# Weight slots assigned by the order in which they come free, norm steps spread over three quarters of the up product, and weights stored slab by slab

**Profile.** How to read it: one execution, slowest core, us unless ns; L and a number is a source line. 1 busy time by engine, 2 the same in 40 slices (tenths; PEclk the granted TensorE clock), 3 DMA queues, 4 the chain that set the end, 5 groups by cost and what they waited for, 6 DMA issues and landing times.

```text
span 3959.2 us, 62422 instructions; the slowest of 8 cores (3890.1 to 3959.2 us)
## 1 busy us (share of the span) xinstructions
PE 3612.3 (91%) x20695; PEld 2031.9 (51%) x20825; DVE 2221.8 (56%) x4134; ACT 1301.7 (33%) x2617; POOL 321.3 (8%) x374
## 2 busy tenths in 40 slices
PE   6999999978999999998889999988879999999996
PEld 3555554535455565454545555544544555654462
DVE  4545745455575574555565755555547485554553
ACT  3343441403234334132332443423223344332231
POOL 0000000000000000001000000000100000000010
PEclk8899999999999999999999999999989999999998
DMA  8679898969778999797989799969897988997895
GB/s 166 102 118 180 159 164 143 173 95 195 108 147 140 166 179 171 117 192 103 165 128 170 134 163 181 174 101 171 127 152 125 159 140 147 194 165 109 158 164 108
DMA packets 550599, 589.08 MB, mean 149 GB/s; under 512 B 140068, under 2 KB 500948, under 8 KB 550224
## 3 DMA queue, kind: packets, MB, share of 16 engines
q0 software_dynamic: 371232, 379.15, 66.0%
q1 hardware_dynamic: 179056, 205.94, 21.1%
HBM read 858.38 MB, written 75.49 MB: 236 GB/s over the span
## 4 chain that ended last, share of the span: by engine, by line
PE 65%; DMA 16%; DVE 9%; issue 7%; SPq 1%; ACT 1%; DVEq 1%; POOL 0%; POOLq 0%; ACTq 0%
PE ps L851 18%; PE ps L686 16%; PE ps L813 9%; PE ps L842 6%; DMA wslot<-w_up 4%; DMA hT<-htok 4%; PE ps L833 4%; DMA wslot<-w_down 4%; PE ps L775 3%; DMA wslot<-w_bb 3%; PE ps L823 3%; PE ps L763 2%; PE ps L783 2%; DMA wslot<-w_in 1%; SPq L1694 1%
## 5 line engine op out<-in xcount | busy, mean ns | idle before, releaser
L851 PE MATMUL ps<-hT,wslot 128*128 128x384 bf16 (+1 forms) x6144 | 963.9, 320 | 36.2 <-DMA wslot<-w_up 36.2
L851 PEld LDWEIGHTS ps<-hT,wslot 128*128 128x128 bf16 x6144 | 603.9, 99 | 387.9 <-issue 48.5
L686 PE MATMUL ps<-wslot,R 128*128 128x512 bf16 x2657 | 613.4, 389 | 61.7 <-DMA wslot<-w_down 58.2
L1091 ACT ACTIVATE R<-ps 128x384 bf16<-128x384 f32 (+1 forms) x768 | 361.9, 472 | 881.8 <-PE ps L851 881.8
L813 PE MATMUL ps<-hT,wslot 128*128 128x384 bf16 (+1 forms) x3072 | 543.0, 322 | 11.1 <-DVE R L1554 8.4
L1577 DVE TENSOR_TENSOR R<-R 128x384 bf16<-128x384 bf16 (+1 forms) x768 | 254.8, 345 | 477.4 <-ACT R L1091 476.6
L686 PEld LDWEIGHTS ps<-wslot,R 128*128 128x128 bf16 x2704 | 269.7, 100 | 396.2 <-issue 95.4
L813 PEld LDWEIGHTS ps<-hT,wslot 128*128 128x128 bf16 x3072 | 298.9, 99 | 179.5 <-issue 16.6
L1078 ACT ACTIVATE mixtmp<-ps 128x384 bf16<-128x384 f32 (+1 forms) x384 | 181.0, 473 | 566.9 <-PE ps L813 443.9
L833 PE MATMUL ps<-R,wslot 128*128 128x384 bf16 (+1 forms) x1536 | 272.6, 325 | 12.8 <-DMA wslot<-w_bb 12.8
L783 PE MATMUL ps<-hT,wslot 128*128 128x384 bf16 (+1 forms) x1536 | 260.6, 328 | 14.8 <-DVE R L1554 14.8
(11 more groups left out here) (148 smaller groups left out, 3795.6 us busy)
## 6 DMA issues: line engine op xcount, KB each, us to landing
wslot<-w_in POOLq DMA_DIRECT2D x108, 1024.0 KB, 11.7
wslot<-w_up POOLq DMA_DIRECT2D x96, 1024.0 KB, 15.7
wslot<-w_down POOLq DMA_DIRECT2D x96, 1024.0 KB, 16.7
yp<-oT SPq DMA_DIRECT2D x128, 512.0 KB, 8.8
xin<-yp SPq DMA_DIRECT2D x111, 512.0 KB, 11.1
wslot<-w_bb POOLq DMA_DIRECT2D x24, 1024.0 KB, 15.0
wslot<-w_out POOLq DMA_DIRECT2D x24, 1024.0 KB, 17.2
wslot<-w_ba POOLq DMA_DIRECT2D x12, 1024.0 KB, 10.3
```

Source lines behind the costliest of these rows:

```text
L686: last = pe.matmul(bank[:, 0:512], lhsT=lhs(k), rhs=rhs(k), start=begin and k == 0, stop=k == 7, skip_group_check=not begin)
L851: last = pe.matmul(bank[:, 0:N], lhsT=w[:, k, j % 4 * 128:(j % 4 + 1) * 128], rhs=hT[:, k, t0 + n0:t0 + n0 + N], start=k == 0, stop=k == 7)
L1091: act.activation(out=fT[:, j, n0:n0 + N], in_=bank[:, 0:N], func=AF.Relu).then_inc(act_up, 1)
```

**Starting point.**

| | before |
|---|---|
| time, median of 3 runs | 3966.52 us (3947.01 to 4008.98) |
| profiled execution, its time | 3960.23 us |
| profiled execution, span of the slowest core | 3959.2 us |
| TensorE matmul busy | 3612.3 us, 91% |
| VectorE busy | 2221.8 us, 56% |
| ScalarE busy | 1301.7 us, 33% |
| DMA queue of the weight loads, share of 16 engines | 66.0% |
| DMA queue of the other transfers, share of 16 engines | 21.1% |
| granted TensorE clock, the eight cores | 0.960 to 0.971 of full speed |

**Reference program.**

```python
def layer(x, buf, start_pos, w_in, w_pg, pool_scale, w_s, b_s, ln_g, ln_b,
          w_ba, w_bb, w_out, w_up, w_down, g_pre_mix, g_post_mix, g_pre_ffn, g_post_ffn):
    h = rmsnorm(x, g_pre_mix)
    z = h @ w_in                                    # (B, T, 4608): a | u | v | ga | gb
    a, u, v, ga, gb = z[..., :c0], z[..., c0:c1], z[..., c1:c2], z[..., c2:c3], z[..., c3:]
    ya, new_buf = pool_mixer(a, buf, start_pos, w_pg, pool_scale)
    yb, v_rows = spatial_gating(jax.nn.gelu(u), jax.nn.gelu(v), w_s, b_s, ln_g, ln_b)
    m = jax.nn.sigmoid(ga) * (ya @ w_ba) + jax.nn.sigmoid(gb) * (yb @ w_bb)
    x = x + rmsnorm(m @ w_out, g_post_mix)
    f = jnp.square(jax.nn.relu(rmsnorm(x, g_pre_ffn) @ w_up)) @ w_down
    x = x + rmsnorm(f, g_post_ffn)
    return x, new_buf, v_rows
```

**Patch.** Each slab now goes into the slot whose holder is freed first: `free_order` lists the slabs of a phase in the order in which TensorE and VectorE are done with them (for a chunk of the down product b11, b22, b12, b21), and `plan_slots` assigns slots by it. The load of a slab waits for the slab that it pushes out. In DRAM all the weights of the slabs lie in one tensor, slab by slab, each partition's 4096 values side by side; before, a partition's values were eight rows of 512 values. The host lays them out. The norm steps end at 0.75 of the phase's weight in every feed-forward phase, and the h steps that follow a feed-forward phase are two steps apart instead of one.

```diff
 def steps_of(p):
-    return n + 2 + 6 + 2 * (n - 1) + 4 + n
+    return n + 2 + 6 + 2 * (n - 1) + 4 + 2 * n

-STEPS = [spread(p, steps_of(p), 0.95 if is_ffn(p) and p < LAST else 0.9 if p == LAST else 1.0) for p in range(NPHASE)]
+STEPS = [spread(p, steps_of(p), 0.75 if is_ffn(p) else 1.0) for p in range(NPHASE)]

+def free_order(p):
+    out = slab_order(p)
+    if is_ffn(p):
+        out = out[:8] + [("dn", 4 * c + q) for c in range(2) for q in (0, 3, 2, 1)]
+    return out

-for _p in range(NPHASE):
-    for _name in slab_order(_p):
-        SLAB[(_p, *_name)] = len(SLABS)
-        SLABS.append((_p, *_name))
+def plan_slots():
+    rank = {}
+    for p in range(NPHASE):
+        for name in free_order(p):
+            rank[(p, *name)] = len(rank)
+    held = [None] * NSLOT
+    loads = [0] * NSLOT
+    for p in range(NPHASE):
+        for name in slab_order(p):
+            k = len(SLABS)
+            SLAB[(p, *name)] = k
+            SLABS.append((p, *name))
+            slot = min(range(NSLOT), key=lambda i: -1 if held[i] is None else rank[SLABS[held[i]]])
+            loads[slot] += 1
+            SLOT.append(slot)
+            LOAD_NO.append(loads[slot])
+            PUSHED.append(held[slot])
+            held[slot] = k

         def slab_view(k):
-            t = wslot[k % NSLOT]
+            t = wslot[SLOT[k]]

         def slab_source(k):
             p, name, s = SLABS[k]
-            ...
-            return w.rearrange("(k p) n -> p k n", p=128)[:, :, c0:c0 + 512]
+            return w_slab[p // 6, SLAB_NO[(name, s)]]

         def part(q, s, part_name):
-                first, pitch = base + 6 + 2 * (n - 1) + 3, 1
+                first, pitch = base + 6 + 2 * (n - 1) + 3, 2

                 def slab(name, s=0):
-                        pe.wait_ge(slab_in[k % NSLOT], 16 * (k // NSLOT + 1))
+                        pe.wait_ge(slab_in[SLOT[k]], 16 * LOAD_NO[k])

         def gpsimd_program(pool):
-                if k >= NSLOT:
-                    for free_sem, free_val in slab_freed(k - NSLOT):
+                if PUSHED[k] is not None:
+                    for free_sem, free_val in slab_freed(PUSHED[k]):
                         pool.wait_ge(free_sem, free_val)
-                pool.dma_start(out=slab_view(k), in_=slab_source(k)).then_inc(slab_in[k % NSLOT], 16)
+                pool.dma_start(out=slab_view(k), in_=slab_source(k)).then_inc(slab_in[SLOT[k]], 16)
```

More of the change, by code:

```diff
@@ L236, in slab_order @@
     return [(x, 0) for x in a + ["u0", "u1", "ga0", "ba", "ga1", "gb0", "bb0", "gb1", "bb1", "out0", "out1"]]
+def free_order(p):
[3 more added lines that the diff above has]
+    return out
+MIX_SLABS = ["a", "v0", "v1", "u0", "u1", "ga0", "ba", "ga1", "gb0", "bb0", "gb1", "bb1", "out0", "out1"]
+SLAB_NO = {(x, 0): i for i, x in enumerate(MIX_SLABS)}
+SLAB_NO.update({("up", s): 14 + s for s in range(8)})
+SLAB_NO.update({("dn", s): 22 + s for s in range(8)})
 SLABS = []
 SLAB = {}
-for _p in range(NPHASE):
-    for _name in slab_order(_p):
-        SLAB[(_p, *_name)] = len(SLABS)
-        SLABS.append((_p, *_name))
+SLOT = []
+LOAD_NO = []
+PUSHED = []
+def plan_slots():
[16 more added lines that the diff above has]
+            held[slot] = k
+plan_slots()
 def build():
@@ L258, in build @@
     sp_in = din("sp", [DEPTH, 240, 512])
-    w_in = din("w_in", [DEPTH, D, DIN])
+    w_slab = din("w_slab", [DEPTH, 30, 128, 4096])
     w_pg = din("w_pg", [DEPTH, 4, 128, 128])
@@ L265, in build @@
     ln_b = din("ln_b", [DEPTH, 1024])
[L266 to L270, removed]
     g_pre_mix, g_post_mix, g_pre_ffn, g_post_ffn = [
@@ L1402, in slab_wait @@
                     k = SLAB[(p, name, s)]
-                    v.wait_ge(slab_in[k % NSLOT], 16 * (k // NSLOT + 1))
+                    v.wait_ge(slab_in[SLOT[k]], 16 * LOAD_NO[k])
                     return slab_view(k)
@@ L1831, with _columns, _slabs @@
 _NC = None
+def _columns(w, c0):
+    return w[:, :, c0:c0 + 512].reshape(DEPTH, 8, 128, 512).transpose(0, 2, 1, 3).reshape(DEPTH, 128, 4096)
+def _slabs(w_in, w_ba, w_bb, w_out, w_up, w_down):
+    out = np.empty((DEPTH, 30, 128, 4096), np.float32)
+    first = {"v": (w_in, C_V), "u": (w_in, C_U), "ga": (w_in, C_GA), "gb": (w_in, C_GB), "bb": (w_bb, 0), "out": (w_out, 0)}
+    for i, name in enumerate(MIX_SLABS):
+        if name == "a":
+            out[:, i] = _columns(w_in, C_A)
+        elif name == "ba":
+            out[:, i] = w_ba.reshape(DEPTH, 4, 128, 1024).transpose(0, 2, 1, 3).reshape(DEPTH, 128, 4096)
+        else:
+            w, c0 = first[name[:-1]]
+            out[:, i] = _columns(w, c0 + 512 * int(name[-1]))
+    for s in range(8):
+        ks = 2 * (s // 4) + s % 2
+        out[:, 14 + s] = _columns(w_up, 512 * s)
+        out[:, 22 + s] = _columns(w_down[:, 1024 * ks:1024 * (ks + 1)], 512 * (s % 4 // 2))
+    return out
 def kernel(x_prompt, x_sample, state_pool, w_in, w_pool_grp, pool_scale, w_spatial, b_spatial,
@@ L1841 @@
     x_prompt = f(x_prompt); x_sample = f(x_sample); state_pool = f(state_pool)
-    shared = dict(w_in=f(w_in), w_pg=f(w_pool_grp), pool_scale=f(pool_scale), w_sp=f(w_spatial),
-                  b_sp=f(b_spatial).reshape(DEPTH, 1024), ln_g=f(ln_v_g), ln_b=f(ln_v_b), w_ba=f(w_branch_a),
-                  w_bb=f(w_branch_b), w_out=f(w_out), w_up=f(w_up), w_down=f(w_down), g_pre_mix=f(g_pre_mix),
+    shared = dict(w_slab=_slabs(f(w_in), f(w_branch_a), f(w_branch_b), f(w_out), f(w_up), f(w_down)), w_pg=f(w_pool_grp), pool_scale=f(pool_scale), w_sp=f(w_spatial),
+                  b_sp=f(b_spatial).reshape(DEPTH, 1024), ln_g=f(ln_v_g), ln_b=f(ln_v_b), g_pre_mix=f(g_pre_mix),
                   g_post_mix=f(g_post_mix), g_pre_ffn=f(g_pre_ffn), g_post_ffn=f(g_post_ffn))
```

**Estimate beforehand.** TensorE was taken to set the time, busy 3612 of 3959 us. Savings of about 70, 75 and 15 us (other weight waits) made 160 us off 3966, less 10 us given back: 3815 us, range 3745 to 3905.

**After the run.** New time over old: 1.0475, so slower.

| | before | after |
|---|---|---|
| ratio of after to before, 95% interval | | 1.0475 (1.0411 to 1.0539) |
| profiled execution, its time | 3960.23 us | 4143.23 us |
| span of its slowest core | 3959.2 us | 4142.2 us |
| spans of the eight cores | 3890.1 to 3959.2 us | 3980.2 to 4142.2 us |
| TensorE matmul busy | 3612.3 us | 3616.8 us |

A forecast was written before the change was run, and what follows sets the result against it.

The forecast's parts named there:

- TensorE sets the time, and the change can win only its idle time.: TensorE is busy 3612 of 3959 us, so a scheduling change can only win the 347 us in which it idles.
- Handing on the slots in free order removes the waits for w_down and w_up.: In TensorE's waits for slabs of w_down and w_up, earlier loads would take away 75 of 94.4 us.
- 70 of TensorE's 98.5 us of waiting for VectorE's sum into oT would go: At L1429, about 70 of 98.5 us would go through slots in free order and earlier norm steps spaced by two.
- 10 us given back as VectorE crowds into three quarters of up: In the up product, VectorE's crowding would give back 10 us of the 160 us won.
- The layout shortens the loads; nothing extra was counted for it.: On the DMA engines, the slab layout should shorten the loads' 66.0% share; nothing extra was counted for it.
- Its strongest way to a slower time: On shared DMA engines, large weight packets delay transposes and token loads; waits grow by 90 us, to 4055 us; slower 0.05.

**Why the prediction was wrong.**

The prediction was 3815 us, with a range of 3745 to 3905; the kernel took 4143.23 us, 4.8% more than before. The main cause of the measured outcome is the slab layout: with the slots and norm steps of the change, but the weights in DRAM as before, the kernel took 3789.64 us, 3.7% less than before, so the layout costs 354 us on top. It does so through the packets and through the transposes: with slabs one behind the other in DRAM, but in rows of 512 values (packets of 1024 bytes), the kernel took 3799.69 us, and with the packets of 8192 bytes but without the transposing DMA 3756.62 us (an unknown part of which comes from the transposes' own time). Each of the two is needed for the loss; how packets on the same engines slow each other so much stays open. Without the layout the time would have lain in the range, in part by luck: 124 us of idle time went and 46 us of TensorE's busy time at a higher clock, for which the prediction had no term.

- **TensorE sets the time, and the change can win only its idle time.** The first half held: the loss is for the most part idle time. Between the change with the old layout and the whole change, both on core 0 and with 20825 matmuls on record, the span grows by 354 us: 303 us of idle time (222.8 to 525.4) and 51 us of busier TensorE. The second goes with the clock, 0.979 and 0.938 of full speed, and it could be won as well: with the slots alone TensorE was busy 3560.3 us instead of 3612.3, at a clock of 0.978 instead of 0.961 on the slowest core. In the two stretches that show a collision of transposes and weight loads, the busy time of each engine is (stretch, its length, PE, PEld, DVE, ACT, POOL, PEclk, DMA share, GB/s), in the kernel after and then with rows of 512 values:

```profile
2656.00:2701.00 45.00, 35.59 (x208) 20.79 (x207) 11.79 (x20) 17.20 (x36) 1.59 (x3) 0.89 1.16 113
2701.00:2756.00 55.00, 27.63 (x127) 12.79 (x125) 15.82 (x33) 6.82 (x14) 1.06 (x2) 0.77 1.11 106
```

```profile
2424.00:2469.00 45.00, 45.00 (x279) 27.10 (x277) 22.17 (x46) 21.80 (x45) 3.49 (x4) 1.00 1.21 208
2469.00:2524.00 55.00, 50.09 (x223) 22.25 (x227) 32.50 (x30) 8.15 (x14) 4.37 (x5) 0.97 0.95 139
```

  TensorE is busy 63.2 us of 100 instead of 95.1, and where it starved the granted clock fell to 0.77, that is, it spent part of the stretch at 1.2 GHz.

- **Handing on the slots in free order removes the waits for w_down and w_up.** Right: 75 of 94.4 us were forecast to go; 79 went with the slots alone, and 72 with slots and steps together. With the slots alone the kernel took 3800.73 us, 3.5% less than before.

- **70 of TensorE's 98.5 us of waiting for VectorE's sum into oT would go, since VectorE would no longer wait for w_down and the norm steps would end earlier.** The size was near (84 us went with slots and steps together), but the forecast did not say how much each of the two would give. With the slots alone VectorE's wait for w_down fell from 144.1 to 44.7 us, and yet TensorE still stood 93.2 us for that sum: with the slots in place, it is the norm steps ahead of the sum that make it late. Ending them earlier took the wait to 14.6 us.

- **10 us given back as VectorE crowds into three quarters of up.** Too little, and in another place: TensorE's waits behind VectorE's preparation of the next layer's spatial weights, whose steps stand among the same up groups, rose from 12.1 to 66.6 us. So the norm steps moved a wait and hardly shortened the kernel: 0.9653 of the time before without them, 0.963 with them.

- **The layout shortens the loads; nothing extra was counted for it.** This is the step that failed. The loads' share did fall (66.0 to 55.9% of the engines), and the prediction looked at that share alone: what longer weight packets do to the transposes on the same engines stood in its sum at nothing. Its strongest way to a slower time named just this, at 90 us, for which it gave no working, and a chance of 5%. The layout cost 354 us. Between the change with the old layout and the whole change, TensorE's waits for weights rose from 52.8 to 178.2 us, its waits for the sum into oT from 14.6 to 74.7 us, and idle time for which the profile shows no wait from nothing to 84.5 us. So VectorE, which reuses three norm buffers in one order with its squares and sums, passes on a part of the delay, and the waits for weights grew by twice as much. The trace of before held a warning: a transpose is 121,856 / 119 / 16 = 64 packets on each engine, and if every one of them had to wait for one weight packet, an estimate is 64 x 0.113 = 7 us behind packets of 1024 bytes (112.7 ns on the mean before) and, with a packet of 8192 taken as eight of those, 58 us. That does not price the loss, but it is not nothing.

The Trainium skill, page "DMA: Bandwidth & Descriptors", section "Queues, rings and completion order", says that an engine takes turns between the queues that have work, a whole packet at a time. The collision does not come out that way, if a packet record of the trace is such a packet. At about 740 ns for a weight packet, its mean in stretches of 2 us without transposes, 64 turns are an estimate of 47 us, and the transposes of the collision took 42.9 us at the median; but that they agree is luck. In the two stretches of low rate (2666 to 2686 and 2716 to 2738.5 us) 840 packets of 256 bytes started and only 115 of 8192, where turns would give about as many of each. By turns the weights would also keep nearly their full pace, and all streams together moved 7 to 49 GB/s, and a load took 41.7 us. Why the two slow each other down by that much was not settled.

Of packets, the Trainium skill, page "DMA: Bandwidth & Descriptors", section "SWDGE vs HWDGE vs iDMA", says that they are preferably of at most 4096 bytes. At that very size the kernel took 1.0078 of the time before, against 0.9655 with 1024 bytes.

**What to carry to other kernels.**

Before making a DMA's rows longer, look for a stream of small packets on the same engines (here a transposing DMA) and for an engine that waits for it in order, and measure the layout by itself: here it made the loads' share smaller and the kernel slower. Medians say nothing on this (the transposes landed in 14.9 us at the median, 15.3 before, but in 84.5 at the longest, 23.8 before); look at the longest landing of every stream on the engines. The share of the engines does not price the collision, and neither does a count of packets; no run here gave a rule that does. When a step is moved out of the way of one wait, look at what else stands in the place where it goes, since most of what is won can come back there as another wait.

**What the runs showed of the hardware.**

With weight loads in packets of 8192 bytes and a transposing DMA both under way, the 16 engines twice moved 7 to 49 GB/s for some 20 us in the 100 us shown, their packet records filling all of that time; with packets of 1024 bytes at the same point of the program they stayed above 70 GB/s while the transposes ran, and above 140 in most slices. Over the whole span, slices of 2.5 us with engines at least 80% busy and less than 50 GB/s number 1, 59 and 138 at 1024, 4096 and 8192 bytes, and none at 8192 bytes without transposes. Single packets wait long rather than all of them a little: at 8192 bytes, 92% of the 256-byte packets took under 60 ns, but one took 14.2 us, and one weight packet 26.5 us. The longest transpose took 25.8, 58.2 and 84.5 us at 1024, 4096 and 8192 bytes. And the large packets win little by themselves: 8192 bytes took 625 ns at the median and 1024 bytes 98 ns, so eight small ones take 784 ns.
